# Six places instead of four in the ring of gathered value rows of an expert layer

### Which function is being tuned?

```python
D_MODEL = 1024; SEQ = 512; CTX_LEN = 256; DEPTH = 2
PEER_HEADS = 8; PEER_KEYS = 128; PEER_TOPK = 16; PEER_TOKEN_BLOCK = 128

def peer_ffn(h, w_q, sub_k1, sub_k2, exp_u, exp_v):
    B, L, D = h.shape
    tok = h.reshape(-1, PEER_TOKEN_BLOCK, D)

    def block(hb):
        q1, q2 = jnp.split(split_heads(hb @ w_q, PEER_HEADS), 2, axis=-1)
        s1 = jnp.einsum('thd,kd->thk', q1, sub_k1, preferred_element_type=jnp.float32)
        s2 = jnp.einsum('thd,kd->thk', q2, sub_k2, preferred_element_type=jnp.float32)
        v1, i1 = lax.top_k(s1, PEER_TOPK)
        v2, i2 = lax.top_k(s2, PEER_TOPK)
        cand_s = (v1[..., :, None] + v2[..., None, :]).reshape(hb.shape[0], PEER_HEADS, PEER_TOPK * PEER_TOPK)
        cand_i = (i1[..., :, None] * PEER_KEYS + i2[..., None, :]).reshape(hb.shape[0], PEER_HEADS, PEER_TOPK * PEER_TOPK)
        best_s, pos = lax.top_k(cand_s, PEER_TOPK)
        idx = jnp.take_along_axis(cand_i, pos, axis=-1)
        gate = jax.nn.softmax(best_s, axis=-1).astype(hb.dtype)
        act = jax.nn.gelu(jnp.einsum('thkd,td->thk', exp_u[idx], hb))
        return jnp.einsum('thk,thkd->td', gate * act, exp_v[idx])

    return lax.map(block, tok).reshape(B, L, D)

def trunk_layer(xc, xl, c, c_ctx, cos, sin, lp, last):
    ...
    xl_new = xl + mod_l[2] * branch_merge(a_l, s_l, m_l, gate_l, lp['w_branch'], lp['w_out'])
    ...
    h2 = modulate(rms_norm(xl_new, lp['g_norm2']), mod_l[3], mod_l[4])
    xl_new = xl_new + mod_l[5] * peer_ffn(h2, lp['peer_w_q'], lp['peer_k1'], lp['peer_k2'], lp['peer_u'], lp['peer_v'])
```

### What does the change do?

The ring `vb` of gathered V rows has six places instead of four, and GpSimd's wait ahead of a V gather reaches one pair further back. The room in SBUF (local memory) comes from: a matrix of equal constants kept as one column that is read with stride 0; rotation and selection matrices cut to their used columns; `smalls` without its padding; `tokout`, the buffer between the accumulators and the transposes at the end of a tile, at half size, so that its two halves take turns; `wring` with four places instead of five; the rings `idx` and `gate` with 22 units instead of 24.

```diff
--- before.py
+++ after.py
@@ -25,11 +25,12 @@
 PH, PK, TOPK, NEXP = 8, 128, 16, 128 * 128
 NEG = -3.0e38
 GELU_C = 0.7978845608028654
-W_SLOTS, W_LEN = 5, 1024
-U_RING, V_RING, IDX_RING, DG_RING = 6, 4, 24, 8
+W_SLOTS, W_LEN = 4, 1024
+U_RING, V_RING, IDX_RING, DG_RING = 6, 6, 22, 8
 DIAG_LEAD, SUM_LAG = 2, 11
 PAIRS = 8
 CTX_S, A_S, B_S = 0, 1, 2
+SEL_KV, SEL_CQ, SEL_64, SEL_QK = 32, 64, 96, 128
 BG_STEP = 4.2
 
 
@@ -37,11 +38,11 @@
 
     f = np.float32
     ident = np.eye(P, dtype=f)
-    ones = np.full((P, P), 1.0 / D, f)
-    rot = np.zeros((P, P), f)
+    ones = np.full((P, 1), 1.0 / D, f)
+    rot = np.zeros((P, ROPE), f)
     for j in range(16):
-        rot[80 + j, 64 + j] = -1.0
-        rot[64 + j, 80 + j] = 1.0
+        rot[80 + j, j] = -1.0
+        rot[64 + j, 16 + j] = 1.0
     t = np.arange(SEQ)
     nf = ROPE // 4
     inv = (np.float32(10000.0) ** (-np.arange(nf, dtype=f) / np.float32(nf))).astype(f)
@@ -56,17 +57,17 @@
         fold[32 * g, 0] = fold[32 * g + 1, 1] = 1.0
     half = np.zeros((P, 64), f)
     half[np.arange(P), np.arange(P) % 64] = 1.0
-    sel = np.zeros((P, 4, 66), f)
-    sel[:64, 0, 32] = sel[64:, 0, 33] = 1.0 / 64
-    sel[:64, 1, 32] = 1.0 / 64
-    sel[64:96, 1, 33] = 1.0 / 32
-    sel[:, 2, 32] = 1.0 / KV_RANK
-    sel[:, 3, 32] = 1.0 / Q_RANK
+    sel = np.zeros((P, 160), f)
+    sel[:, SEL_KV] = 1.0 / KV_RANK
+    sel[:, SEL_CQ] = 1.0 / Q_RANK
+    sel[:64, SEL_64] = sel[64:, SEL_64 + 1] = 1.0 / 64
+    sel[:64, SEL_QK] = 1.0 / 64
+    sel[64:96, SEL_QK + 1] = 1.0 / 32
     return np.concatenate([ident, ones, rot, cs.reshape(P, -1), iota.reshape(P, -1), fold, half,
-                           sel.reshape(P, -1)], axis=1)
-
-
-N_CONST = 3 * P + 2 * SEQ + 16 + 2 + 64 + 4 * 66
+                           sel], axis=1)
+
+
+N_CONST = P + 1 + ROPE + 2 * SEQ + 16 + 2 + 64 + 160
 
 
 def program(nc, x, ctx_in, na_bias, sg_w, sg_b, peer_u, peer_v, w_mod, w_q, w_k, w_v, w_cq, w_ckv, w_kr, w_uq, w_uk,
@@ -86,9 +87,9 @@
         X = sb("X", [P, DK, T])
         consts = sb("consts", [P, N_CONST])
         ident = consts[:, 0:P]
-        ones = consts[:, P:2 * P]
-        rot = consts[:, 2 * P:3 * P]
-        o = 3 * P
+        ones = consts[:, P:P + 1].broadcast_to([P, P])
+        rot = consts[:, P + 1:P + 1 + ROPE]
+        o = P + 1 + ROPE
         cosT = consts[:, o:o + SEQ]
         sinT = consts[:, o + SEQ:o + 2 * SEQ]
         o += 2 * SEQ
@@ -96,12 +97,11 @@
         fold = consts[:, o + 16:o + 18]
         half_id = consts[:, o + 18:o + 82]
         o += 82
-        sel_of = [consts[:, o + 66 * m:o + 66 * m + 66] for m in range(4)]
-        SEL_64, SEL_QK, SEL_KV, SEL_CQ = range(4)
-
-        smalls = sb("smalls", [P, LAYERS, 80])
+        sel = consts[:, o:o + 160]
+
+        smalls = sb("smalls", [P, LAYERS, 76])
         modraw = [smalls[:, l, 0:48] for l in range(LAYERS)]
-        gain_of = [smalls[:, l, 48:80] for l in range(LAYERS)]
+        gain_of = [smalls[:, l, 48:76] for l in range(LAYERS)]
         modcs = sb("modc", [P, LAYERS, 48, 2])
         modc_of = [modcs[:, l] for l in range(LAYERS)]
         G_N1, G_N2, G_Q, G_K, G_SG, G_CQ, G_CKV, G_QQ, G_KN, G_KR = 0, 8, 16, 17, 18, 22, 24, 25, 26, 27
@@ -128,7 +128,7 @@
         modrow = vb[:, 0, 0:512].rearrange("p (a n) -> p a n", a=2)
         cS = vb[:, 0, 512:768].rearrange("p (k n) -> p k n", k=DK)
         cT = vb[:, 0, 768:784].rearrange("p (k n) -> p k n", k=DK)
-        tokout = sb("tokout", [P, DK, P])
+        tokout = sb("tokout", [P, 4, P])
         topv = sb("topv", [P, 2, 16])
         topi = sb("topi", [P, 2, 16], U32)
         topif = sb("topif", [P, 2, 16])
@@ -256,6 +256,7 @@
 
         def topk_step():
             u, part = divmod(bgs["front"], 7)
+            assert part < 6 or bgs["a"] >= PAIRS * (u - IDX_RING + 1)
             bgs["front"] += 1
             plan.append(("topk", u, part) if part < 4 else ((("gnorm", u), ("relay", u), ("index", u))[part - 4]))
 
@@ -753,8 +754,8 @@
                     cnt["sq"] += 1
                     pe.wait_ge(sq_ready, cnt["sq"])
                     which, q0, q1 = it["pick"][0]
-                    off = 32 - it["row"]
-                    ins = nc.tensor.matmul(bank(cnt["held"])[0:32, 0:N], sel_of[which][q0:q1, off:off + 32],
+                    off = which - it["row"]
+                    ins = nc.tensor.matmul(bank(cnt["held"])[0:32, 0:N], sel[q0:q1, off:off + 32],
                                            sq[q0:q1, i % 3, :], start=(i == 0), stop=(i == len(items) - 1),
                                            skip_group_check=True)
                     if i == len(items) - 1:
@@ -778,7 +779,7 @@
                     key = it["key"] + ("rope",)
                     bk = fill(key)
                     emptied(pe, it["key"] + ("spread",))
-                    fills(nc.tensor.matmul(bk[64:96, 0:N], rot[64:96, 64:96], it["rope"], start=True, stop=True), key)
+                    fills(nc.tensor.matmul(bk[64:96, 0:N], rot[64:96, :], it["rope"], start=True, stop=True), key)
                     cnt["rope"] += 1
                 elif op == "batch_end":
                     _, l, name = step
@@ -927,11 +928,11 @@
                     ins.then_inc(v_used, 1)
                 elif op == "tail":
                     tile = step[1]
-                    pe.wait_ge(acc_copied, 2 * tile + 2)
                     for hf in range(2):
+                        pe.wait_ge(acc_copied, 2 * tile + hf + 1)
                         bk = misc_job(("tail", tile, hf))
                         for j in range(4):
-                            ins = nc.tensor.transpose(bk[:, j * P:(j + 1) * P], tokout[:, 4 * hf + j, :], ident)
+                            ins = nc.tensor.transpose(bk[:, j * P:(j + 1) * P], tokout[:, j, :], ident)
                         ins.then_inc(misc_full, 1)
 
         @block.scalar
@@ -1140,7 +1141,9 @@
                         act.wait_ge(misc_full, misc_no[("tail", last_tail[0], 1)] + 1)
                     last_tail[0] = tile
                     for a in range(2):
-                        nc.scalar.activation(tokout[:, 4 * a:4 * a + 4, :], bank(ACC[a]).rearrange("p (k q) -> p k q", k=4),
+                        if a:
+                            act.wait_ge(misc_full, misc_no[("tail", tile, 0)] + 1)
+                        nc.scalar.activation(tokout, bank(ACC[a]).rearrange("p (k q) -> p k q", k=4),
                                              ACT.Copy).then_inc(acc_copied, 1)
 
         @block.vector
@@ -1435,8 +1438,8 @@
                 elif op == "sum":
                     _, u, r = step
                     p = PAIRS * u + r
-                    if p >= 2:
-                        pool.wait_ge(v_used, p - 1)
+                    if p >= V_RING // 2:
+                        pool.wait_ge(v_used, p - V_RING // 2 + 1)
                     for g in range(2):
                         j = 2 * r + g
                         n = TOPK * u + j
@@ -1524,7 +1527,7 @@
     return np.concatenate([chunks('b_mod'), chunks('g_norm1'), chunks('g_norm2'), stacked('na_g_q', 'na_g_q'),
                            stacked('na_g_k', 'na_g_k'), chunks('sg_g'), chunks('mla_g_cq'), chunks('mla_g_ckv'),
                            stacked('mla_g_qn', 'mla_g_qr'), stacked('mla_g_kn'), stacked(None, 'mla_g_kr'),
-                           np.zeros((LAYERS, P, 4), np.float32)], axis=2)
+                           ], axis=2)
 
 
 def kernel(**inputs):
```

### Where does the old version spend its time?

One profiled execution on the slowest core, in us unless ns is written; L12 is line 12 of the kernel. 1 busy time (PEld: TensorE's weight loads), 2 busy tenths in 40 slices (PEclk: granted clock), 3 DMA queues, 4 the chain that ended last, 5 costly groups with the idle time before them and its releaser, 6 DMA issues.

```text
span 5844.8 us, 57345 instructions
## 1 busy us (share of the span) xinstructions
PE 4550.0 (78%) x19168; PEld 2474.8 (42%) x19168; DVE 3051.8 (52%) x8176; ACT 1242.3 (21%) x3643; POOL 2733.3 (47%) x2566
## 2 busy tenths in 40 slices
PE   7998887788988878986755558999788798555555
PEld 4477543434664345552311115568534465111111
DVE  1212757865137766466666422421676746666642
ACT  1311223333112321122101103531232111111110
POOL 0000555665115545656676750000465566777775
PEclk9799988988988899997866768999888899666666
DMA  5554989988548888998999981113787899999997
GB/s 190 187 180 150 345 305 341 340 302 298 199 156 295 301 293 330 392 362 312 360 352 349 357 302 57 51 63 136 262 326 278 308 387 377 352 358 358 352 368 272
DMA packets 464130, 1651.90 MB, mean 283 GB/s; under 512 B 51168, under 2 KB 57440, under 8 KB 463840
## 3 DMA queue, kind: packets, MB, share of 16 engines
q0 software_dynamic: 368640, 1342.34, 61.9%
q1 hardware_dynamic: 95200, 305.90, 14.5%
HBM read 1645.94 MB, written 2.10 MB: 282 GB/s over the span
## 4 chain that ended last, share of the span: by engine, by line
PE 51%; DMA 17%; DVE 13%; POOL 10%; issue 6%; ACT 3%; SPq 0%; DVEq 0%; ACTq 0%; POOLq 0%; PEldq 0%
PE banks L646 15%; DMA vb<-in_peer_v_dram,idx 15%; PE banks L924 14%; POOL vb L1443 6%; DVE ub L1383 5%; POOL ub L1432 4%; PE banks L735 3%; PE banks L662 3%; PE banks L834 3%; PE banks L811 2%; PE banks L772 2%; DMA ub<-in_peer_u_dram,idx 1%; PE banks L822 1%; PE banks L757 1%; ACT region L988 1%
## 5 line engine op out<-in xcount | busy, mean ns | idle before, releaser
L924 PE MATMUL banks<-vb,dg 128*64 128x512 f32 x5120 | 1670.8, 784 | 862.5 <-DMA vb<-in_peer_v_dram,idx 805.9
L1432 POOL DMA_INDIRECT ub<-in_peer_u_dram,idx x1280 | 1424.3, 1113 | 1835.9 <-DVE idx L1371 1352.3
L1383 DVE CUSTOM_DVE_ANT_0 ub<-ub,h2cur 128x1024 f32<-128x1024 f32 x1280 | 1531.9, 1223 | 780.6 <-DMA ub<-in_peer_u_dram,idx 659.4
L1443 POOL DMA_INDIRECT vb<-in_peer_v_dram,idx x1280 | 1308.5, 1022 | 1256.6 <-PE banks L924 934.6
L924 PEld LDWEIGHTS banks<-vb,dg 128*64 128x64 f32 x5120 | 423.8, 167 | 1838.2 <-issue 1591.1
L646 PE MATMUL banks<-region,wring 128*128 128x256 f32 x3840 | 882.4, 389 | 31.3 <-ACT region L988 25.3
L646 PEld LDWEIGHTS banks<-region,wring 128*128 128x128 f32 x3840 | 738.8, 195 | 212.4 <-issue 102.0
L1134 ACT ACTIVATE dg<-consts,wgt 128x64 f32<-128x64 f32 x1280 | 358.9, 337 | 967.6 <-PE banks L924 516.4
L646 PE MATMUL banks<-h2T,wring 128*128 128x256 f32 x1280 | 315.6, 404 | 20.8 <-ACT h2T L988 20.8
L1326 DVE SCALAR_TENSOR_TENSOR region<-region,banks 128x256 f32<-128x256 f32 x120 | 50.4, 420 | 500.8 <-PE banks L646 500.6
L735 PE MATMUL banks<-region,wring 128*128 128x256 f32 (+1 forms) x1056 | 260.5, 403 | 49.0 <-ACT region L988 49.0
(11 more groups left out here) (146 smaller groups left out, 3942.1 us busy)
## 6 DMA issues: line engine op xcount, KB each, us to landing
wring<-w_gate_dram SPq DMA_DIRECT2D x120, 512.0 KB, 4.5
wring<-w_mod_dram SPq DMA_DIRECT2D x96, 512.0 KB, 4.7
wring<-w_pq_dram SPq DMA_DIRECT2D x80, 512.0 KB, 6.1
wring<-w_branch_dram SPq DMA_DIRECT2D x60, 512.0 KB, 5.1
wring<-w_out_dram SPq DMA_DIRECT2D x40, 512.0 KB, 4.3
ub<-in_peer_u_dram,idx POOLq DMA_INDIRECT x1280, 6.4
vb<-in_peer_v_dram,idx POOLq DMA_INDIRECT x1280, 6.2
region<-in_na_rpb_dram SPq DMA_DIRECT2D x64, 256.0 KB, 3.2
```

The source lines that it names most:

```text
L924: ins = nc.tensor.matmul(bank(ACC[a])[64 * g:64 * g + 64, :], dg[:, n % DG_RING, :], vb[:, n % V_RING, a * 512:(a + 1) * 512], start=first ...
L1383: nc.vector.tensor_tensor_reduce(out=ub[:, n % U_RING, :], in0=ub[:, n % U_RING, :], in1=h2cur[:, g, :], scale=1.0, scalar=0.0, op0=ALU.mu ...
L1432: pool.indirect_dma_start(ub[:, n % U_RING, :], None, u_rows, bass.IndirectOffsetOnAxis(ap=idx[:, u % IDX_RING, j:j + 1], axis=0)).then_in ...
L1443: pool.indirect_dma_start(vb[:, n % V_RING, :], None, v_rows, bass.IndirectOffsetOnAxis(ap=idx[:, u % IDX_RING, j:j + 1], axis=0)).then_in ...
```

### What were the times without the change?

| | before |
|---|---|
| median of three runs | 5836.68 us |
| the profiled execution's own time | 5846.55 us |
| its span | 5844.8 us |
| PE, PEld busy | 4550.0 us (78%), 2474.8 us (42%) |
| DVE, ACT, POOL busy | 3051.8 us (52%), 1242.3 us (21%), 2733.3 us (47%) |
| moved by DMA | 1651.90 MB, mean 283 GB/s |
| of it by the gather queue | 1342.34 MB, 61.9% of 16 engines' span |
| chain that ended last | PE 51%, DMA 17%, DVE 13%, POOL 10%, issue 6%, ACT 3% |

### What was expected?

It took TensorE's wait for late-issued V rows as the cost, with nearly full DMA engines limiting the gather-only stretches. Sum: 5836.7 - 45 (gather-only) - 80 (mixed) + 25 (weights) + 15 (tail) = about 5755 us, range 5675 to 5850.

### Did it help?

Change in run time: -4.1%.

The changed kernel takes 5605.66 us (median of 8 runs, 5585.73 to 5614.9) against 5837.9 us for the kernel before, measured beside it. The ratio is 0.959 with a 95% interval of 0.957 to 0.9611, so it is 4.1% faster; the medians differ by 232 us. The forecast was 5755 us in a range of 5675 to 5850, so the direction was right and the gain 2.8 times the forecast 83 us.

The account below looks back on a forecast made before the run.

Parts of the forecast that it names:

- the DMA engines are already 0.96 busy at 355 GB/s: Gather-only stretch from 4900 to 5800 us: DMA engines called nearly full, though 346.6 us of TensorE's V wait lie there.
- a deeper queue can fill only the remaining 3 to 4%: Gather-only stretches, 4900 to 5800 us and about 600 us before 3500: a gain of 45 us over the two.
- The mixed stages: Outside the gather-only stretches: of about 200 us of TensorE's wait for V, somewhat less than half comes back, 80 us.
- One weight place fewer: Where gathers crowd the queues: four places leave three chunks to cover weight landings, a few waits, about 25 us lost.
- The half-size tail buffer: At the tile tails: copy and transposes alternate, some 1.5 us in each of ten tiles, 15 us lost.

### Why the prediction had the direction right and the size wrong

**The main cause, with its number.** GpSimd issues the gathers of U and V rows in one serial stream. With four V places it stood still in that stream until TensorE had used an old pair. In the two stretches where gathers run alone (2737 to 3517 us and 4830 us to the end, before the change) it had next to no other idle time but its issue: in the last one 700.8 us busy, 175.9 us of issue and 119.8 us of waits made up 996.5 of 1014 us. With six places the wait for V places fell by 92 and 94 us in the two, and each of them got about 90 us shorter, some 180 of the 240 us between the profiled spans. With the V ring put back to four places and all the rest of the change kept, the kernel took 5860.5 us and the wait over the whole kernel, 934.6 us before the change and 222.7 after it, was back at 955.8 us; with the two places given to the U ring it took 5867.4 us.

**The step that failed: "the DMA engines are already 0.96 busy at 355 GB/s", and so "a deeper queue can fill only the remaining 3 to 4%".** This gave 45 us for the gather-only stretches, where about 180 were to be had. The 0.96 was that of 4900 to 5800 us; over the two whole stretches the share was 0.90 and 0.94, so the same rule, applied to all of them, would have allowed some 140 us. The share was taken for a measure of how much more the engines could carry. In the last stretch the share went from 0.94 to 0.99 and the rate from 348 to 381 GB/s, 9.5%; within it, runs of gathers reached 410 GB/s at a share of 1.03. Three runs show that the engines were not the bound. With V rows of half the length, a quarter fewer bytes a pair, the kernel before shortened its two stretches by only 1.9% and 2.6%, and the changed kernel, cut in the same way, did not shorten them at all (730 and 954 us against 688 and 922). And with 0.60 us of tiny memsets a pair put into GpSimd's stream of the changed kernel, both stretches grew, by 200 us together or 0.71 us a pair, and the kernel took 5819.7 us; the wait for V places was only 15.3 and 2.9 us in them, with six places there, and the DMA share was 0.92 and 0.94 at only 336 and 341 GB/s. So a share of 0.90 to 0.94 goes with 334 to 348 GB/s and doesn't say that the engines are full.

The Trainium skill, page "DMA: Bandwidth & Descriptors", section "Bandwidth", has 425 GB/s for a single core with large transfers. By that, 355 GB/s would have left 20% (an estimate from the page), not 4; the trace bears the direction out, with 410 GB/s over 50 us after the change.

**What could have been read beforehand.** First, the rate that the kernel before reached itself, near the start of the last stretch (bounds, busy times, clock, DMA share, GB/s):

```profile
4860.00:4880.00 20.00, 17.68 (x83) 11.37 (x81) 14.90 (x47) 4.65 (x15) 13.40 (x14) 1.00 1.02 414
```

Against 414 GB/s at a share of 1.02, a mean of 348 was no limit. Second, the row of GpSimd. Its busy share of 0.66 and 0.69 in these stretches looked like room, but each gather also has 0.30 us of issue, which the profile does not count as busy. In the last stretch busy time, issue and waits filled 98% of the time. Where an engine's idle time is made up only of its issue and one kind of wait, the stretch can shrink by as much as that wait: 125.9 + 115.7 us were the ceiling of what this ring could give there, and the wait lost 187 of them.

**The mixed stages: about right.** Outside the gather-only stretches TensorE's wait for V rows was put at about 200 us, and somewhat less than half of it, 80 us, was counted as gain. The traces have 172 us there before and 91 us after, 81 us less, and the stages in which mixers and gathers run together became about 75 us shorter. No row stood behind the share of a half, so its closeness is partly luck. The largest part lies in the first mixed stage (37 us), where TensorE's wait for V rows went from 58.5 to 32.0 us; in the two other long ones it was only 30.2 and 28.5 us, so little was to be had. GpSimd's waiting didn't vanish there but moved to the U ring: 99.5 us of waits ahead of U gathers in the whole kernel became 538.9 us.

**One weight place fewer: the size about right, the place wrong.** 25 us were counted, for weight chunks that land late beside the gathers. The cost lies ahead of the first gather: the second norm of the kernel, the first mark behind its start, comes at 538 to 546 us in all traces with four weight places and at 524 to 527 us in all with five. With four V places, five weight places against four gave 526 against 545 us there, and 19 us on the whole by medians, 10 by the ratios. Part of it shows as waits for the modulation weights, 25.0 us before and 32.9 us after. In the whole changed kernel the wait for gate weights, the chunks feared for, is 5.5 us.

**The half-size tail buffer: 15 us counted, none seen.** With four V places and five weight places the kernel had the small tail buffer, the small constants and 22 index units, and took 5841.4 us beside 5841.8 us before, ratio 1.0014 (0.9995 to 1.0033), an interval that by itself leaves room for up to 19 us. But TensorE's waits at the tail transposes, for the copies and for VectorE, were 35.8 us before and 31.7 us after.

**What sets the length of a gather on GpSimd.** Most gathers take 0.94 us, but their mean was 1.0 to 1.2 us. The traces show when one is longer: when it begins while a dot product of VectorE is running. Two lines of the changed kernel (start, duration):

```profile
4720.46 1.22 DVE L1386 CUSTOM_DVE_ANT_0 ub<-ub,h2cur 128x1024 f32<-128x1024 f32 x1
4720.77 1.72 POOL L1435 DMA_INDIRECT ub<-in_peer_u_dram,idx  x1 [0.30 <-issue]
```

The gather ends 0.81 us after the dot product. So do, to within 0.01 us, 443 of the 446 gathers of the changed kernel that begin with 0.3 us or more of a dot product still to run. 404 of the 407 gathers above 1.3 us begin inside a dot product, and gathers that begin outside one have a mean of 0.95 us. With V rows of half the length, 128 instead of 60 of the U gathers of the last stretch began with so much of a dot product left, and this makes 45 of the 47.5 us by which they got longer. In that stretch GpSimd's busy time grew by 52 us in all, while its waits for places and dot products fell by only 27 us, and so fewer bytes made the changed kernel 36 us slower instead of a little faster. The Trainium skill, page "GPSIMD Engine Reference", section "Specifications", says that GpSimd shares its SBUF interfaces with VectorE and contends with VectorE instructions that have two SBUF inputs, as the dot products have here. The trace agrees in so far as a gather that meets a running dot product ends 0.81 us after it.

**What stays open.** No run changed the dot products, so that the shared interface is what holds the gathers is not shown by an experiment. Nor is it known why more of them fell together with half rows.

### What carries over to other kernels?

For a stream of transfers issued by one engine, add up that engine's busy time, its issue time and its waits over a stretch: if they fill the stretch, the stretch can shrink by as much as a wait in the stream does, whatever the DMA share says. Put the place in the ring that the stream stands still for; the same memory in the neighbouring ring gave nothing here. Before a DMA share near 1 is taken for a limit, compare GB/s with the highest that the same trace reaches. When an issuing engine's instructions vary in length, look at what its neighbours run at the moment they begin.

### What did the runs show of the hardware?

- A DMA share of 0.90 to 0.94 went with 334 to 348 GB/s for rows of 4 KB, a share of 0.97 to 0.99 with 378 to 381 GB/s, one of 1.02 to 1.03 (the profile's share can pass 1) with 410 to 414 GB/s, and a share of 0.81 to 0.83 with 267 to 276 GB/s where half of the rows had 2 KB. From 348 to 381 GB/s, 9.5% more, the share rose by 5%.
- GpSimd needs 0.93 us at least for a gather of 128 rows and 0.30 us between two, and hardly more or less for rows of 2 KB than of 4 KB (medians of 0.954 and 0.938 us for V gathers). So the size of a row sets the most that this stream can move: 410 GB/s were reached with 4 KB.
- A gather that begins while a dot product of VectorE over two tiles in SBUF (128x1024, fp32, 1.22 us) has 0.3 us or more to run ends 0.81 us after it. One that begins before the dot product does is hardly lengthened (362 of them after the change, mean 0.948 us).
- The granted clock of TensorE in the last stretch rose from 0.71 to 0.78, a mean between its two levels of 1.2 and 2.4 GHz (0.5 and 1.0), as its waits for V rows there went from 138 of up to 6.2 us to 132 of up to 4.8 us; over the whole kernel the mean matmul of the sum went from 784 to 742 ns. With the memsets in GpSimd's stream the clock was 0.70 there with six places too, so it went with the pace of the gathers and not with the number of places.
